# The first norm of an encoder kernel: turning x before it is normalised, and applying the row factors after the product

### Which function is being tuned?

```python
def rms_norm(x, w):
    y = xf * lax.rsqrt(jnp.mean(xf * xf, axis=-1, keepdims=True) + RMS_EPS)
    return (y * w.astype(jnp.float32)).astype(x.dtype)

def short_conv_mixer(h, w_in, conv_k, w_out):
    bcu = h @ w_in                          # (1024 x 1024) @ (1024 x 3072)
    gb, gc, u = jnp.split(bcu, 3, axis=-1)
    z = gc * u
    zp = jnp.pad(z, ((0, 0), (1, 1), (0, 0)))
    conv = zp[:, :-2] * conv_k[0] + zp[:, 1:-1] * conv_k[1] + zp[:, 2:] * conv_k[2]
    return (gb * conv) @ w_out

# layer 0: x = x + short_conv_mixer(rms_norm(x, w), ...); x = x + hier_moe(rms_norm(x, w2), ...)
# layer 1: the same with latent attention in place of the convolution
```

### What does the change do?

TensorE turns x as it is loaded, tiles 0 to 3 into four pairs of banks. ScalarE writes the high part (times the gain) straight from PSUM in 128x128 pieces, and VectorE the low part. The sums of squares are taken between these; GpSimd makes rstd and a diagonal matrix of it for each tile, and TensorE multiplies a matrix of ones by the diagonals, which spreads rstd over all partitions as a row. gc is multiplied by the row's square (for gc and u together) and gb by the row, both on VectorE, in place of ScalarE's copies. x tiles 4 to 7 are loaded behind the first two units of `w_in`, and the third unit ahead of the small loads.

```diff
@@ -605,6 +605,10 @@
     taps = piece(KD, 3)
+    rstd_row = piece(S)
+    rstd_row_2 = piece(S)
+    ones_f = piece(P)
+    diagonal = piece(NT, P)
@@ -631,11 +635,21 @@
     products = sems("products")
-    g_copied = sems("g_copied")
+    x_squares = sems("x_squares")
+    x_var_ready = sems("x_var_ready")
+    x_rstd_ready = sems("x_rstd_ready")
+    diagonal_ready = sems("diagonal_ready")
+    rstd_spread = sems("rstd_spread")
+    rstd_copied = sems("rstd_copied")
+    x_turned = sems("x_turned")
+    x_high_ready = sems("x_high_ready")
+    x_low_ready = sems("x_low_ready")
+    gc_scaled = sems("gc_scaled")
+    gb_scaled = sems("gb_scaled")
     z_half = sems("z_half")
     y_ready = sems("y_ready")
-    norm0 = Norm(c, sems, 0, False, (6, 7), split=hT_split)
+    TURN_BANKS = ((6, 7), (0, 1), (2, 3), (4, 5), (6, 7), (6, 7), (6, 7), (6, 7))
     norm1 = Norm(c, sems, 1, True, (6, 7), logit_bank=5)
@@ -650,15 +664,22 @@
             gain(0, "conv_norm_w", 0)
-            for t in range(NT):
+
+            def load_x(t):
                 sp.dma_start(c.x[:, t, :], ins["x"][0, t * P:(t + 1) * P, :]).then_inc(x_loaded[t], 16)
+            for t in range(NT // 2):
+                load_x(t)
             load_unit(0, 0, 0)
             load_unit(0, 1, 1)
+            for t in range(NT // 2, NT):
+                load_x(t)
+            sp.wait_ge(w_low_ready, 1)
+            load_unit(0, 2, 0)
             for j in range(3):
@@ -671,13 +692,14 @@
-            def load_units(pair, n):
-
-                for v in range(n):
+            def load_units(pair, n, first=0):
+
+                for v in range(first, n):
                     sp.wait_ge(w_low_ready, 6 * pair + v + 1)
-            with sp.Fori(0, KD // 2 - 1) as pair:
+            load_units(0, 6, first=1)
+            with sp.Fori(1, KD // 2 - 1) as pair:
                 load_units(pair, 6)
@@ -689,6 +711,7 @@
             step.mark(pool.memset(c.ones[:, :], 1.0))
+            step.mark(pool.memset(ones_f, 1.0))
             step.mark(pool.memset(c.before[:, :], 1.0))
@@ -713,19 +736,29 @@
-            for t in range(NT - 1):
-                norm0.pool_rstd(pool, t)
+            def find_rstd(t):
+                pool.wait_ge(x_var_ready, t + 1)
+                pool.tensor_tensor(c.rstd[:, t:t + 1], c.var[:, t:t + 1], c.minus_half[:, 0:1],
+                                   ALU.pow).then_inc(x_rstd_ready, 1)
+                pool.wait_ge(x_rstd_ready, t + 1)
+                pool.tensor_scalar(diagonal[:, t, :], c.ident[:, :], c.rstd[:, t:t + 1], None,
+                                   ALU.mult).then_inc(diagonal_ready, 1)
+
             low_part(0, 0, 0)
             low_part(1, 1, 1)
-            norm0.pool_rstd(pool, NT - 1)
-            for u in range(2, 6):
+            for t in range(2):
+                find_rstd(t)
+            low_part(2, 2, 0)
+            for t in range(2, NT):
+                find_rstd(t)
+            for u in range(3, 6):
                 low_part(u, u % 3, u % 2)
-        N_CONST = 12
+        N_CONST = 13
@@ -739,50 +772,85 @@
-            for t in range(NT + 2):
-                if t < NT:
-                    act.wait_ge(x_loaded[t], 16)
-                    norm0.act_squares(act, t)
-                if t >= 2:
-                    norm0.act_rows(act, t - 2)
-                if t == NT - 2:
-                    high_part(0, 0)
-                    high_part(0, 1)
-
-            def copies(pair, i, ends=False):
-                ct = 2 * pair + i
+            def high_x(t):
+                for k in range(KD):
+                    if k % 4 == 0:
+                        act.wait_ge(x_turned, 2 * t + k // 4 + 1)
+                    last = act.activation(hT_split[:, HIGH, k, t * P:(t + 1) * P],
+                                          c.ps[:, TURN_BANKS[t][k // 4], k % 4 * P:(k % 4 + 1) * P],
+                                          ACT.Copy, scale=c.norm_w[:, 0, k:k + 1])
+                    if k % 4 == 3:
+                        last.then_inc(x_high_ready, 1)
+
+            def squares(t):
+                wait(act, x_squares, t - 3)
+                act.activation(c.rows[:, t % 4, :], c.x[:, t, :], ACT.Square, accum_out=c.sumsq[:, t:t + 1]).then_inc(x_squares, 1)
+
+            def high_parts(pair, i, h):
+                for j in ((0, 1), (2,))[h]:
+                    high_part(pair + i, 3 * (1 - i) + j)
+
+            act.wait_ge(gain_loaded, 16)
+            high_x(0)
+            high_x(1)
+            high_part(0, 0)
+            high_x(2)
+            high_x(3)
+            high_part(0, 1)
+            squares(0)
+            squares(1)
+            high_part(0, 2)
+            for t in range(NT // 2, NT):
+                high_x(t)
+                if t < NT - 1:
+                    squares(2 * (t - NT // 2) + 2)
+                    squares(2 * (t - NT // 2) + 3)
+
+            for i in range(2):
                 for h in range(HT):
-                    n = HT * ct + h
-                    act.wait_ge(products, n + 1)
-
-                    wait(act, z_half, n - 1)
-                    act.activation(gc[:, h, :], c.ps[:, 3 * h + 1, :], ACT.Copy).then_inc(g_copied, 1)
-                    wait(act, y_ready, ct)
-                    act.activation(gb[:, h * BANK:(h + 1) * BANK], c.ps[:, 3 * h, :], ACT.Copy).then_inc(g_copied, 1)
-
-                    if not ends:
-                        for j in ((0, 1), (2,))[h]:
-                            high_part(pair + i, 3 * (1 - i) + j)
-
-            high_part(0, 2)
-            act.wait_ge(norm0.turns, 2 * NT)
-            copies(0, 0)
-            copies(0, 1)
+                    act.wait_ge(products, HT * i + h + 1)
+                    high_parts(0, i, h)
             with act.Fori(1, KD // 2 - 1) as pair:
                 for i in range(2):
-                    copies(pair, i)
-            copies(KD // 2 - 1, 0)
-            copies(KD // 2 - 1, 1, ends=True)
+                    for h in range(HT):
+                        act.wait_ge(products, HT * (2 * pair + i) + h + 1)
+                        high_parts(pair, i, h)
+            for h in range(HT):
+                act.wait_ge(products, HT * (KD - 2) + h + 1)
+                high_parts(KD // 2 - 1, 0, h)
+            act.wait_ge(products, HT * KD)
             out_projection.act_program(act)
         def _(dve):
+            def low_x(t):
+                for g in range(2):
+                    dve.wait_ge(x_high_ready, 2 * t + g + 1)
+                    for j in range(4):
+                        k, cols = 4 * g + j, slice(t * P, (t + 1) * P)
+                        last = dve.scalar_tensor_tensor(out=hT_split[:, LOW, k, cols],
+                                                        in0=c.ps[:, TURN_BANKS[t][g], j * P:(j + 1) * P],
+                                                        scalar=c.norm_w[:, 0, k:k + 1], in1=hT_split[:, HIGH, k, cols],
+                                                        op0=ALU.mult, op1=ALU.subtract)
+                    last.then_inc(x_low_ready, 1)
+
+            def find_var(t):
+                dve.wait_ge(x_squares, t + 1)
+                dve.tensor_scalar(c.var[:, t:t + 1], c.sumsq[:, t:t + 1], 1.0 / D, EPS,
+                                  ALU.mult, ALU.add).then_inc(x_var_ready, 1)
+
             dve.wait_ge(gain_loaded, 16)
-            for t in range(NT + 3):
-                if t < NT:
-                    norm0.dve_var(dve, t)
-                if t >= 3:
-                    norm0.dve_evacuate(dve, t - 3)
+            for t in range(NT // 2):
+                low_x(t)
+            for t in range(NT // 2):
+                find_var(2 * t)
+                find_var(2 * t + 1)
+                low_x(NT // 2 + t)
+            dve.wait_ge(rstd_spread, 1)
+            dve.tensor_copy(rstd_row, c.ps[:, 6:8, :].rearrange("p a b -> p (a b)")).then_inc(rstd_copied, 1)
+            dve.wait_ge(rstd_copied, 1)
+            dve.tensor_tensor(rstd_row_2, rstd_row, rstd_row, ALU.mult).then_inc(rstd_copied, 1)
+            dve.wait_ge(rstd_copied, 2)
             dve.memset(z[:, 0:1], 0.0).then_inc(z_edges, 1)
@@ -794,7 +862,13 @@
                     n = HT * (ct + i) + h
-                    dve.wait_ge(g_copied, 2 * n + 1)
+                    cols = slice(h * BANK, (h + 1) * BANK)
+                    dve.wait_ge(products, n + 1)
+                    dve.tensor_tensor(gc[:, h, :], c.ps[:, 3 * h + 1, :], rstd_row_2[:, cols],
+                                      ALU.mult).then_inc(gc_scaled, 1)
+                    dve.tensor_tensor(gb[:, cols], c.ps[:, 3 * h, :], rstd_row[:, cols],
+                                      ALU.mult).then_inc(gb_scaled, 1)
+                    dve.wait_ge(gc_scaled, n + 1)
                     dve.tensor_tensor(z[:, 1 + h * BANK:1 + (h + 1) * BANK], gc[:, h, :],
@@ -804,7 +878,7 @@
                                                    op0=ALU.mult, op1=ALU.add))
-                dve.wait_ge(g_copied, 2 * HT * (ct + i + 1))
```

(33 more changed lines are left out.)

### Where does the old version spend its time?

One profiled execution on the slowest core, in us unless ns is written; L12 is line 12 of the kernel. 1 busy time (PEld: TensorE's weight loads), 2 busy tenths in 40 slices (PEclk: granted clock), 3 DMA queues, 4 the chain that ended last, 5 costly groups with the idle time before them and its releaser, 6 DMA issues. The chain is left out here.

```text
span 2752.9 us, 35712 instructions
## 1 busy us (share of the span) xinstructions
PE 2357.1 (86%) x12046; PEld 1438.4 (52%) x12046; DVE 769.6 (28%) x2177; ACT 644.7 (23%) x1336; POOL 502.2 (18%) x763
## 2 busy tenths in 40 slices
PE   7999996888888888878899999999598888888883
PEld 5888782333333333357688888768233333333331
DVE  4222342000000000055766666434210000000003
ACT  3111321111111111133455555542111111111111
POOL 2222211212221121211111111011122212222120
PEclk9999997999999999989999999999799999999996
DMA  4111219999999999960000000101899999999997
GB/s 120 48 54 31 77 70 367 423 424 423 423 421 419 418 417 423 389 247 1 9 9 17 8 8 0 61 16 42 355 422 423 424 424 422 422 419 422 416 388 284
DMA packets 136760, 701.17 MB, mean 255 GB/s; under 512 B 36192, under 2 KB 65888, under 8 KB 87536
## 3 DMA queue, kind: packets, MB, share of 16 engines
q1 hardware_dynamic: 116208, 666.65, 59.3%
q0 software_dynamic: 20480, 33.64, 3.2%
HBM read 687.59 MB, written 46.14 MB: 267 GB/s over the span
## 5 line engine op out<-in xcount | busy, mean ns | idle before, releaser
L1337 PE MATMUL ps<-arena 128*64 128x512 f32 x1536 | 445.7, 724 | 207.7 <-issue 109.9
L1318 PE MATMUL ps<-arena 128*64 128x384 f32 x2048 | 348.6, 494 | 2.1 <-DVE arena L1222 2.1
L1337 PEld LDWEIGHTS ps<-arena 128*64 128x64 f32 x1536 | 127.2, 160 | 419.4 <-issue 359.5
L1318 PE MATMUL ps<-gate_up,arena 128*64 128x384 f32 x2048 | 344.4, 489 | 0.0
L1222 DVE TENSOR_TENSOR arena<-ps,xw 128x512 f32<-128x512 f32 x128 | 88.5, 692 | 685.8 <-PE ps L1308 685.8
L843 PE MATMUL ps<-hT_split,w_split 128*128 128x512 f32 x1152 | 265.3, 392 | 3.1 <-DVE hT_split L317 3.1
L843 PEld LDWEIGHTS ps<-hT_split,w_split 128*128 128x128 f32 x1152 | 217.4, 189 | 49.1 <-DVE hT_split L317 3.9
L1231 DVE TENSOR_TENSOR arena<-arena,ps 128x192 f32<-128x192 f32 x128 | 45.4, 354 | 692.5 <-ACT arena L1128 692.5
L1133 ACT ACTIVATE arena<-ps 128x512 f32<-128x512 f32 x128 | 76.5, 597 | 675.8 <-PE ps L1337 665.8
L1318 PEld LDWEIGHTS ps<-arena 128*64 128x64 f32 x2048 | 143.3, 138 | 173.4 <-issue 166.2
L1318 PEld LDWEIGHTS ps<-gate_up,arena 128*64 128x64 f32 x2048 | 141.8, 137 | 168.4 <-issue 159.2
(11 more groups left out here) (218 smaller groups left out, 2926.5 us busy)
## 6 DMA issues: line engine op xcount, KB each, us to landing
arena<-in_exp_w_down SPq DMA_DIRECT2D x128, 1536.0 KB, 19.9
arena<-in_exp_w_gate SPq DMA_DIRECT2D x64, 1536.0 KB, 17.9
arena<-in_exp_w_up SPq DMA_DIRECT2D x64, 1536.0 KB, 26.1
gate_up<-in_exp_w_gate SPq DMA_DIRECT2D x64, 1536.0 KB, 18.5
gate_up<-in_exp_w_up SPq DMA_DIRECT2D x64, 1536.0 KB, 27.0
arena<-in_conv_w_in SPq DMA_DIRECT2D x24, 512.0 KB, 3.8
arena<-y_rows SPq DMA_DIRECT2D x12, 1024.0 KB, 8.2
h_rows<-rows SPq DMA_DIRECT2D x16, 512.0 KB, 2.6
```

What stands on the lines that cost most here:

```text
L1318: last_ = pe.matmul(c.ps[row:row + RANKS, 2 + slot, 0:FF], xT[:, slot, j, half, :], w_gate_up[w_slot][:, i, (4 * half + j) * FF:(4 * half ...
L1337: last_ = pe.matmul(c.ps[half * RANKS:(half + 1) * RANKS, 6 + slot, :], hidden[:, slot, j, :], w_down[:, slot, j, half * BANK:(half + 1) * ...
```

### How long did it take before?

| what | us |
|---|---|
| median of three runs | 2750.97 |
| the profiled execution, its own time | 2754.65 |
| its span in the trace | 2752.9 |
| PE busy in the span | 2357.1 (86%) |
| PE busy in 0 to 20 us | 5.06 |
| PE busy in 20 to 40 us | 15.24 |
| PE busy in 40 to 60 us | 19.72 |
| L843 (products of the input projection), PE MATMUL x1152 | 265.3 |

### What happened to the run time?

Run time stayed within half a per cent, down by 0.17%.

Over 20 runs of each, the changed kernel takes 2746.34 us (2741.04 to 2750.63) and the kernel before 2751.32 us (2747.74 to 2756.15). The ratio is 0.9983, with a 95% interval of 0.9976 to 0.9989: 4.7 us less, between 3.0 and 6.6 us. The profiled execution has a span of 2743.4 us against 2752.9 us. This pair differs by 9.5 us, more than the medians do; single executions of either kernel lie up to 10 us apart, so what the two traces say of the late stages has to be held against more traces.

The account below looks back on a forecast made before the run. TensorE was taken to set the pace in the input products, behind a chain through all engines. 2751.0 - 10.1 (earlier start) + 1.5 (added matmuls) + 0.9 (longer VectorE chain) = 2743.3 us, range 2739.5 to 2748.5.

Parts of the forecast that it names:

- The start: Ahead of the first input product: high and low parts run as a pipeline, through near 17.7 us; products start some 10 us earlier.
- The costs of the pipeline: Evacuating four x tiles: VectorE 4 times 2.15 us; ScalarE about 0.25 us per 128x128 copy, 8 us, plus 1.1 us weight unit.
- What is given back in the stage: Input-product stage and its end: about 1.5 us of TensorE matmuls and about 0.9 us of waiting for VectorE's last chain.
- The products with ones: In TensorE's bound stage: eight f32 matmuls of 128 columns, costing about 1.5 us.
- the longer VectorE chain: At the output projection's wait for hT: two 0.69 us products by row factors replace one ScalarE copy, about 0.9 us.
- The other added VectorE work: In the input products: some 2.8 us a column tile, hidden under 32 us of matmuls.
- Everything later starts when this stage ends, so the rest shifts along.: All stages behind the input products: shift along with that stage's end, 2751.0 to 2743.3 us.
- The way to the other side: Mid-products: ScalarE copies near 0.5 us and squares hold turns of tiles 5-7; 10 us lost, 2753.5 us; no own chance.
- is there in time: Loads at the start: the third weight unit, issued ahead of the small loads, arrives in time; no size given.
- Turning without statistics and separate banks: Front of the kernel: x turned on landing, near 6.2 us, into four pairs of banks; products some 10 us earlier together.

### Why was the prediction right, and where not?

Forecast were 2743.3 us, a gain of 7.7 us, in a range of 2739.5 to 2748.5 us. Measured were 2746.34 us and a gain of 4.7 us (3.0 to 6.6). The direction and the range held. Up to the end of the stage that was changed the sum came out within 0.1 us, in part because misses cancelled, and the step behind it failed.

**The main cause.** TensorE sets the pace of the input products, and they begin earlier: at 18.77 us instead of 27.81 us. With nothing changed but a wait that holds the first product of the new kernel until 25.71 us, the kernel took 2753.67 us against 2750.79 us of the kernel before on the same chip, and all the gain was gone.

**The start, forecast at about 17.7 us, was 18.77 us.** (The forecast's own terms, 8 us and 1.1 us of ScalarE from 7.3 us on and 1.1 us for the last low parts, give 17.5 us.) The costs of the pipeline were right: a 128x128 high part took 0.26 us (16 in 4.23 us; the estimate was 0.25 us) and a tile's low parts 2.1 us. x landed at 5.78 us, 0.4 us sooner than forecast. What the estimate left out was ScalarE's table load of 1.28 us, which in the kernel before lay at 0.81 us, under the wait for x, and now stood at 6.95 us, behind the first turned banks. The Trainium skill, "ScalarE: Activation LUTs", section "What ACT_TABLE_LOAD costs", gives 1283 ns for the load, and the trace agrees with its 1.28 us. With the table loaded early, by a small copy at the start of ScalarE's program, the first product started at 17.83 us (x at 5.88 us).

**Still the first half ended as forecast, in part by luck.** Some 10.1 us were expected from the start, and 10.20 us had been gained when TensorE began the second 512 rows of the first products. The first twelve matmuls took 4.66 us instead of 5.49 us and the turn behind them 1.03 us instead of 1.39 us, because the full pace came back sooner in this execution; that was not foreseen and made up for the table load. Between first product and second half the three traces with the old stage took 22.63 to 23.29 us and six with the new one 22.07 to 22.87 us, so much of this comes and goes with the execution. The early table load showed only 0.24 us at the output projection in its one trace, for the same reason: its twelve matmuls took 5.39 us, at a granted clock of 0.52 and 0.63 in the stretches from 16 to 24 us.

**What is given back in the stage, forecast at 2.4 us, was 2.42 us.** The products with ones, which spread the row factors, were put at 1.5 us, for which no row stood, and cost 1.86 us of TensorE's time (with seven of the eight left out, 1.62 us came back); the longer VectorE chain was put at 0.9 us and cost 0.56 us. Both misses are small and cancel, by luck. The other added VectorE work hid under the matmuls, as said: TensorE was busy for 230.00 of 230 us in both kernels. So the output projection resumed 7.78 us earlier, at 295.10 us instead of 302.88 us, against 7.7 us in the sum.

**The step that failed: "Everything later starts when this stage ends, so the rest shifts along."** The output projection resumed 7.78 us earlier and the time fell by 4.7 us. The kernel with the held first product reached the projection at 302.57 us, 0.3 us ahead of the kernel before, and still ended 3 us behind it; the changed kernel and six variants of it all lost 1.8 to 3.5 us behind that point, each figure good to about 2.5 us. The loss stands on the many timed runs: single traces scatter by more, and as a sum do not show it. About 1 us is seen in the last stretch, from the last expert's addition to the end (42.4 to 42.9 us instead of 41.6 to 41.9 us), where ScalarE waits longer for the loads of y_rows. The cause stays open. It is not the shift itself, as the held kernel has hardly any. A few dozen more instructions at the start of the kernel before gave a ratio of 0.9999 (0.9990 to 1.0008), and its loads of weights in the new order, with the longer SyncE program that goes with them, 1.0000 (0.9991 to 1.0009); with the loop of those loads rolled up the changed kernel stayed at 0.9984. That another place of the later code costs the time is not excluded: in all seven traces of the new stage, and in none of the three of the old one, a fetch of instructions begins amid those last loads.

**The way to the other side** that was named, ScalarE's small copies and squares holding the turns of tiles 5 to 7, did not come: with 0.26 us a copy the turns took 1.03 us each between matmuls that ran on. But a chain of that kind exists, with a wait for a load in the place of slow copies. With the third weight unit loaded behind the small loads again, ScalarE stood 14.97 us for it ahead of tile 4's high parts, the turn of tile 5 stood 10.07 us, and the kernel took 2760.12 us against 2750.79 us. (The wait of the turn lies within that of ScalarE, and behind it TensorE ran at the lower pace again: the turn itself took 2.06 us instead of 1.03 us.) That the unit "is there in time" was thus a needed step of the forecast, and it held. In the kernel before the same new order of loads changes nothing (2752.32 against 2752.30 us).

**Turning without statistics and separate banks** were forecast as one step. With all eight tiles turned into one pair of banks the first product started at 23.07 us, in an execution in which x landed at 6.43 us (5.78 us in that of the changed kernel, 6.19 us in that of the kernel before). Counted from the landing, 3.65 of the 9.04 us hang on the separate banks and 4.98 us on the rest of the change; 0.41 us are the landing itself.

### What carries over to other kernels?

Ahead of a stage that TensorE bounds, take out of the chain what can be applied after the product; each microsecond of the first product's start counts once, give or take how long the first matmuls run at the lower clock (here up to 1.2 us between traces). Before an operation is moved earlier, read what stands ahead of it in its engine's program order: a load that was in time can become the stall, though it feeds something else, and a table load that lay under a wait can come to lie in the chain. A gain that is read at the end of a stage is not yet the gain at the end of the kernel: a kernel with the change but without its gain (here the held first product) measures what the change costs elsewhere.

### What did the runs show of the hardware that was not expected?

While TensorE stood idle ahead of the first product (7.92 us in the changed kernel), its granted clock fell from 1.00 to 0.50, that is from 2.4 to 1.2 GHz. The Trainium skill, "TensorE: Matmul & The Clock Gate", "Part 1: The HAM clock gate", names the same two levels and idleness as what leads to the lower one; the windows from 16 to 20 us agree, with 0.50 in the changed kernel and 0.52 with the table loaded early.

The clock column has to be read with care at the start of a trace. In the kernel before it says 1.00 for every stretch from 0 to 400 us, and yet TensorE ran at the pace of the lower level until about 33 us. The turns of tiles 1 to 3 took 2.06 us each and that of tile 5 took 1.03 us. And in this stretch of 4 us, with TensorE busy throughout and 1.00 in the clock column, stand 10 matmuls (the x10 behind PE's busy time), where the steady products come to 222 in 50 us, near 18 in 4 us:

```profile
28.00:32.00 4.00, 4.00 (x10) 3.17 (x11) 0.00 (x0) 1.44 (x2) 1.63 (x2) 1.00 0.36 25
```

The trace of the kernel before holds no clock record ahead of 33.8 us, and the column reads 1.00 where there is none. In the changed kernel the record goes back to 1.00 at 22.3 us, and there the distance of the matmuls' starts falls from 0.43 to 0.23 us. So where a record stands it and the pace agree, and ahead of the first record only the pace tells the level. By that pace the 32 transposes of the changed kernel, close behind each other from 5.78 us on, brought the upper level by themselves (tile 0 took 1.94 us, tiles 2 and 3 took 1.04 us each, and the first record says 1.00 from 8.6 us on), where the kernel before, with 1.91 us of idle time between two turns, stayed at 2.06 us a turn. Both kernels thus began their products at the lower clock; it is not a cost of the change.

From the second half of the first products on the stage repeats closely: to the resumed projection it took 254.16 to 254.20 us in six kernels with the new stage, although these kernels' times differ by up to 14 us, and 251.76 to 251.80 us in the three with the old one. The difference is the 2.4 us that the changed stage gives back.
